# Four slots instead of three for the split weights of an expert loop

## The diff under test

The slots of both parts become four. The fourth pair lies where the rows `bc[2]` and `bc[3]` lie (free during the loop), so the loads of the next layer's rows into `bc` now wait until TensorE has used the last weights. ACT makes the high parts of units 0 to 3 before `evac_y`, 4 to 7 before the tanh, 8 to 10 before the turned activations and 11 after the turned tokens.

```diff
+N_W = 4
...
-        w_hi = [split(f"w_hi{i}", hT_at + 4 * i * D, [2, FF]) for i in range(3)]
-        w_lo = [split(f"w_lo{i}", hT_at + 4 * (3 + i) * D, [2, FF]) for i in range(3)]
+        w_hi = [split(f"w_hi{i}", at, [2, FF])
+                for i, at in enumerate([hT_at + 4 * i * D for i in range(3)] + [bcs_at + 8 * D])]
+        w_lo = [split(f"w_lo{i}", at, [2, FF])
+                for i, at in enumerate([hT_at + 4 * (3 + i) * D for i in range(3)] + [bcs_at + 12 * D])]
...
                 if l < DEPTH - 1:
 
+                    sp.sem_inc(passed, 1)
+                    sp.wait_ge(S(l, "w_used"), 2 * n_pairs * UNITS + N_W)
                     for n, (i, q) in enumerate(((0, 1), (0, 0), (1, 1), (1, 0))):
...
-                act_e.sem_inc(S(l, "w_used"), 3)
+                act_e.sem_inc(S(l, "w_used"), N_W)
...
-                            act_e.activation(w_hi[u % 3][:, :, :], raw(s, u), ACT.Copy).then_inc(S(l, "whi_ready"), 1)
-
-                        for u in range(3):
+                            act_e.activation(w_hi[u % N_W][:, :, :], raw(s, u), ACT.Copy).then_inc(S(l, "whi_ready"), 1)
+
+                        for u in range(4):
                             high(u)
                         evac_y(b, s)
-                        for u in range(3, 7):
+                        for u in range(4, 8):
                             high(u)
 
-                        act_e.wait_ge(S(l, "w_used"), b * UNITS + 4 + 3)
+                        act_e.wait_ge(S(l, "w_used"), b * UNITS + 4 + N_W)
                         act_e.activation(th, PS[2][:, :], ACT.Tanh, scale=0.5).then_inc(S(l, "th_ready"), 1)
-                        for u in range(7, 10):
+                        for u in range(8, 11):
                             high(u)
...
                         evac_x(1)
-                        high(10)
                         high(11)
```

More of the change, by code:

```diff
@@ L94, in build @@
         bcs = sb("bc", [P, 4 * D])
+        bcs_at = nc.sbuf_base - 16 * D
         bc = [bcs[:, i * D:(i + 1) * D] for i in range(4)]
@@ L876, in _ @@
                             pool.wait_ge(S(l, "whi_ready"), b * UNITS + u + 1)
-                            pool.tensor_tensor(w_lo[u % 3][:, :, :], raw(s, u), w_hi[u % 3][:, :, :].bitcast(F32),
+                            pool.tensor_tensor(w_lo[u % N_W][:, :, :], raw(s, u), w_hi[u % N_W][:, :, :].bitcast(F32),
                                                ALU.subtract).then_inc(S(l, "wlo_pool"), 1)
@@ L1211, in unit @@
                             one = banks[0] is banks[1]
-                            mm = pe.matmul(banks[k][:, :], x[k], w[u % 3][:, k, :],
+                            mm = pe.matmul(banks[k][:, :], x[k], w[u % N_W][:, k, :],
                                            start=start and i == 0 and (k == 0 or not one),
@@ L1557, in _ @@
                         evac_x(1)
-                        high(10)
                         high(11)
-                act_e.wait_ge(S(l, "w_used"), 2 * n_pairs * UNITS + 3)
+                act_e.wait_ge(S(l, "w_used"), 2 * n_pairs * UNITS + N_W)
                 evac_y(2 * n_pairs, 0)
@@ L2085, in low_w @@
                             dve.wait_ge(S(l, "whi_ready"), b * UNITS + u + 1)
-                            low(w_lo[u % 3][:, :, :], raw(s, u), w_hi[u % 3][:, :, :], "wlo_ready")
+                            low(w_lo[u % N_W][:, :, :], raw(s, u), w_hi[u % N_W][:, :, :], "wlo_ready")
                         for u in DVE_LOWS:
@@ L2096, in _ @@
                         dve.wait_ge(S(l, "gate_step"), b + 1)
-                        dve.wait_ge(S(l, "w_used"), b * UNITS + 8 + 3)
+                        dve.wait_ge(S(l, "w_used"), b * UNITS + 8 + N_W)
                         for half in range(2):
```

## The program it belongs to

```python
def run(args):
    tok_b, e_b = args
    xb = h_pad[tok_b]                        # 128 x 1024
    return (jax.nn.silu(xb @ w_gate[e_b]) * (xb @ w_up[e_b])) @ w_down[e_b]   # 1024x512, 1024x512, 512x1024

y = lax.map(run, (buf_tok.reshape(nb, MOE_BLOCK), blk_exp)).reshape(P, D)
```

## Where the time went without the edit

| what | value |
|---|---|
| time, median of 3 runs | 2522.66 us (2522.63 to 2525.5) |
| the profiled execution | 2526.11 us, its span 2524.3 us |
| busy over the span | PE 88%, DVE 63%, ACT 54%, POOL 33% |
| ACT high parts (L1536) | 768 of 1062 ns |
| VectorE low parts (L2071) | 640 of 1326 ns |
| GpSimd low parts (L877) | 128 of 2744 ns |
| load of the down weights issued at (us) | 904.16 and 923.07: a block takes 18.91 us |
| in 720 to 1240 us, the transposes' weight load waits for VectorE's activations (L2101) | 12.0 us, 28 times, at most 0.4 |
| in 720 to 1240 us, ACT waits for TensorE before a high part | 47.4 us, 163 times, at most 0.5 |

### Its profile

How to read it: one execution, slowest core, us unless ns; L and a number is a source line. 1 busy time by engine, 2 the same in 40 slices (tenths; PEclk the granted TensorE clock), 3 DMA queues, 4 the chain that set the end, 5 groups by cost and what they waited for, 6 DMA issues and landing times.

```text
span 2524.3 us, 37702 instructions
## 1 busy us (share of the span) xinstructions
PE 2219.6 (88%) x12824; PEld 1799.4 (71%) x12824; DVE 1583.7 (63%) x2276; ACT 1351.3 (54%) x1947; POOL 821.5 (33%) x636
## 2 busy tenths in 40 slices
PE   3899998879499999999964999987959999999994
PEld 2888996744377777777743889966447777777773
DVE  2433324643588888888868424255358888888885
ACT  2222225541188888888853222254128888888883
POOL 2210004440144444444425200044014444444441
PEclk7999999999599999999986999988959999999997
DMA  7355343120589999999942562432169999999983
GB/s 284 116 192 202 109 117 94 53 76 26 212 323 362 359 343 354 352 348 357 354 158 99 176 213 76 134 86 86 58 254 341 337 351 351 341 346 345 345 323 123
DMA packets 120522, 579.10 MB, mean 229 GB/s; under 512 B 23664, under 2 KB 25456, under 8 KB 97904
## 3 DMA queue, kind: packets, MB, share of 16 engines
q1 hardware_dynamic: 100848, 556.82, 60.5%
q0 software_dynamic: 19584, 21.03, 2.4%
HBM read 575.67 MB, written 50.86 MB: 248 GB/s over the span
## 4 chain that ended last, share of the span: by engine, by line
PE 74%; DVE 8%; issue 7%; ACT 5%; DMA 3%; POOL 2%; SPq 1%; POOLq 1%; DVEq 0%; ACTq 0%
PE PS L1212 36%; PE PS L970 20%; PE PS L1141 6%; ACT w_hi L1536 3%; PE PS L1239 2%; PE PS L906 2%; PE PS L1016 1%; PE PS L1193 1%; PE PS L1033 1%; PE PS L1001 1%; DVE arena L2101 1%; DVE arena L1740 1%; PE PS L1135 1%; DMA arena<-in_ada_w 1%; POOLq L352 1%
## 5 line engine op out<-in xcount | busy, mean ns | idle before, releaser
L2071 DVE TENSOR_TENSOR w_lo<-arena,w_hi 128x1024 fp32r<-128x1024 f32 x640 | 827.4, 1326 | 132.8 <-ACT w_hi L1536 111.2
L1536 ACT ACTIVATE w_hi<-arena 128x1024 fp32r<-128x1024 f32 x768 | 800.7, 1062 | 118.7 <-PE PS L1212 111.1
L970 PE MATMUL PS<-wc_hi,h_hi 128*128 128x256 f32 x1408 | 412.3, 293 | 26.4 <-DVE h_lo L1748 21.3
L877 POOL TENSOR_TENSOR w_lo<-arena,w_hi 128x1024 fp32r<-128x1024 f32 x128 | 351.2, 2744 | 201.9 <-ACT w_hi L1536 201.9
L970 PE MATMUL PS<-wc_hi,h_lo 128*128 128x256 f32 x1408 | 403.7, 287 | 0.0
L970 PE MATMUL PS<-wc_lo,h_hi 128*128 128x256 f32 x1408 | 403.5, 287 | 0.0
L1212 PE MATMUL PS<-w_lo,x_hi 128*128 128x512 f32 x1024 | 324.1, 398 | 5.6
L1212 PE MATMUL PS<-w_hi,x_hi 128*128 128x512 f32 x1024 | 317.3, 391 | 4.3 <-ACT w_hi L1536 4.3
L970 PEld LDWEIGHTS PS<-wc_hi,h_hi 128*128 128x128 f32 x1408 | 275.3, 196 | 61.3 <-issue 61.3
L1212 PE MATMUL PS<-w_hi,x_lo 128*128 128x512 f32 x1024 | 316.9, 391 | 0.0
L970 PEld LDWEIGHTS PS<-wc_hi,h_lo 128*128 128x128 f32 x1408 | 275.9, 196 | 0.0
(11 more groups left out here) (214 smaller groups left out, 3024.2 us busy)
## 6 DMA issues: line engine op xcount, KB each, us to landing
arena<-in_exp_w_gate SPq DMA_DIRECT2D x64, 2048.0 KB, 9.6
arena<-in_exp_w_up SPq DMA_DIRECT2D x64, 2048.0 KB, 8.9
arena<-in_exp_w_down SPq DMA_DIRECT2D x64, 2048.0 KB, 8.6
arena<-in_w_in SPq DMA_DIRECT2D x64, 512.0 KB, 4.0
arena<-in_ada_w SPq DMA_DIRECT2D x20, 1024.0 KB, 4.9
bc<-in_ada_w SPq DMA_DIRECT2D x20, 1024.0 KB, 4.8
arena<-y_d SPq DMA_DIRECT2D x20, 512.0 KB, 8.5
arena<-in_ada_w SPq DMA_DIRECT2D x4, 2048.0 KB, 14.4
```

The source lines that it names most:

```text
L877: pool.tensor_tensor(w_lo[u % 3][:, :, :], raw(s, u), w_hi[u % 3][:, :, :].bitcast(F32), ALU.subtract).then_inc(S(l, "wlo_pool"), 1)
L970: mm = pe.matmul(bank[:, tile * HC:(tile + 1) * HC], x[:, kk, t * P:(t + 1) * P], y[w % 3][:, k, :], start=(kk == 0 and i == 0 and tile == 0),
L1536: act_e.activation(w_hi[u % 3][:, :, :], raw(s, u), ACT.Copy).then_inc(S(l, "whi_ready"), 1)
L2071: dve.tensor_tensor(dst, src, hi.bitcast(F32), ALU.subtract).then_inc(S(l, ready), 1)
```

## Expected

TensorE was taken to bound the expert loop; gaps of 0.35 + 0.13 + 0.09 = 0.57 us a block, 36 us in 64 blocks, against about 1 us for later loads, gave 2488 us, range 2474 to 2506.

## On the chip

The edit saved 1.5% of the run time.

The changed kernel takes 2484.31 us (2479.51 to 2487.06, 4 runs) against 2522.64 us (2520.36 to 2525.5, 4 runs) of the kernel before: 38.3 us less, a ratio of 0.9848 with a 95% interval of 0.9833 to 0.9863. The profiled execution took 2487.06 us, its span 2485.2 us.

What follows compares the result with a forecast made beforehand.

Steps and rivals of the forecast that it cites:

- What bounds the loop: Steady part of the expert loop: TensorE bounds it, busy 295.05 of 300 us; ACT has a fifth of its time free.
- The way to the other side: Rival: tanh behind four high parts and earlier GpSimd work delay VectorE's gate 0.3 us a block, about 2535 us; slower 0.06.
- The gap at unit 7: Weight load waits for GpSimd's low part; with a fourth slot it is ready about 1.5 us earlier, winning 0.35 us a block.
- The gap at unit 10: Weight load waits 0.3 us for VectorE's low part, mostly hidden under the matmul before; 0.13 us a block counted, mostly gone.
- The third term: VectorE's multiply before the transposes, held about 0.18 us by unit 8's low part; half counted, 0.09 us a block.
- The end of layer 0: Loads of the next layer's rows now wait for the last block of layer 0: a cost of about 1 us.

## Review

### Why the prediction was right, and where its sizes were off

The kernel takes 38.3 us less, and the main cause is the fourth slot. With three slots ACT could make the high part of unit 6 only when TensorE was done with unit 3 (it waited 0.29 us for that at 910.89); behind it came the tanh, and unit 7 itself had to wait for unit 4. With four slots both high parts come earlier, GpSimd's slow low part of unit 7 (2.4 us) is ready in time, and TensorE no longer stands there. With four slots and ACT's order as before for units 7 and 10, a block took 18.42 us instead of 18.93 us, 32.7 us in 64 blocks. ACT's new order gave most of the other 10 us of the loop, at unit 10, and the end of layer 0 took 5.7 us back.

- What bounds the loop. The prediction took TensorE as the limit, with the other engines and the transfers having room. That held: busy 298.76 of 300 us after, and the transfers went from 352 to 365 GB/s along with it, at a share of 0.95 where 0.97 was forecast. The way to the other side, the tanh behind four high parts delaying VectorE's gate and a time of about 2535 us, did not come about.
- The gap at unit 7, where a weight load waited for GpSimd's low part, was forecast at 0.35 us a block, gone. The start of the transposes moved from 1.27 to 0.92 us behind the last but one pair of products, 0.35 us. GpSimd's part had ended 1.10 us after the first product of its unit started and now ends 0.32 us before it, 1.42 us earlier, where 1.5 us was forecast. Of the two reasons given, that ACT goes ahead of the tanh and that it has one unit less to wait for, only the second was needed: behind the tanh, with four slots, the part is 0.95 us earlier and the gap is just as closed, while ahead of it, with three slots, only 0.05 us came back.
- The gap at unit 10, where a weight load waited for VectorE's low part, was forecast at 0.13 us. From its first to its last pair of products it went from 1.05 to 0.93 us, 0.12 us, and it is ACT's order that closes it: with three slots and the order alone 0.13 us came back there, and with unit 10 put back behind the turned tokens it returned at 1.05 us, a block took 0.15 us more, and the kernel 7.7 us more. The prediction let VectorE start that part right after its own activation parts. It does not: it still makes the low parts of the turned tokens first, and starts unit 10 only 0.22 us earlier (1.02 us ahead of the unit's first product, 912.66 and 913.68, instead of 0.80 us, 901.58 and 902.38). That was enough.
- The third term was mis-sized: VectorE's multiply before the transposes of the activations was counted at 0.09 us a block, "half" of 0.18 us. From the first transposes to unit 8 it took 1.94 us before (916.50 to 918.44) and 1.78 us after (909.06 to 910.84), so 0.16 us came back, nearly the whole. VectorE is now done with the low part of unit 8 0.8 us before the multiply can start, instead of just too late; half was a hedge, not something the rows showed. This too came from the slots: with four slots and the old order it took 1.77 us (907.44 to 909.21), with the new order alone still 1.94 us.
- These three make 0.63 us; the block shortened by 0.675 us. The remaining 0.04 us, about 3 us in all, was not located.
- The end of layer 0 was mis-sized too: about 1 us was forecast for the loads of the next layer's rows, which now wait for the last block, and it is 5.7 us. The forecast named no work that they would delay, and that is where the time went. They now start 2.4 us ahead of the last indirect store of outputs, which every engine waits for, and that store took 8.89 us instead of 3.16 us. With the wait alone put into the kernel before, it took 9.25 us and the kernel was 5.3 us slower (ratio 1.0023, 1.0012 to 1.0035).

The two errors are opposite in sign: the loop gave 43.2 us instead of the 36 us summed, the layer end took 5.7 us instead of 1 us. Together 37.5 us instead of 35 us, which is why 2488 us came close to 2484.31 us. That it came so close is partly luck.

### What to carry to other kernels

When one of several producers of a ring of buffers is slow (here 2.4 us on GpSimd against 1.2 us on VectorE), look at how early its input can be made: one slot more gives it about the time of a whole unit (three pairs of products, 1.4 us here; GpSimd's part came 0.95 us earlier with the old order of the work, 1.42 us with the new), and a new order without the slot gives only what lies between two waits (0.05 us). When a new buffer borrows the space of a later load, ask what the moved load will stand in front of, not only when it is ready itself; here four loads that no engine was seen waiting for (VectorE, which uses their rows, was released by a later load) stretched a store that all waited for.

A wait in front of a weight load is not the time that TensorE lost. It waited 0.50 us at unit 7 and lost 0.35 us, and waited 0.28 us at unit 10 and lost 0.12 us: measure from the start of one normal pair of matmuls to the next normal start.

### What the runs showed of the hardware

VectorE's low part of a 128x1024 unit (both of its inputs lie in SBUF, the on-chip memory that the engines work from) takes 1.19 us a piece in a row of four (4.75 us), but the one of unit 8 took 2.25 us before and 2.11 us after. In the profile of before it starts at 914.71 while GpSimd's low part of unit 7 runs until 913.47 + 2.40 = 915.87, and it ends at 916.96, 1.09 us after that; in the profile after it starts at 906.34, GpSimd ends at 907.37, and it ends at 908.45, 1.08 us after that. So it got hardly anything done while the other ran. GpSimd's next low part in the profile after, begun at 907.67 while VectorE was at work until 908.45, took 3.02 us instead of 2.41 us and ended 2.24 us after VectorE. The Trainium skill, SBUF — State Buffer, section "SBUF: two separate sides", says that a VectorE instruction with two inputs in SBUF and a GpSimd instruction that reads SBUF exclude each other, and that the one issued first keeps the port for its whole length; this case's trace agrees in both directions, but for 0.1 to 0.2 us of work that the second one still got done.

The last indirect store of layer 0, 128 rows, took 3.16 us in the two kernels that had issued the four loads of 512 KB 13 us earlier, and 8.89, 9.05, 9.08 and 9.25 us in the four kernels that issued them 2.4 us before it.
